# The mixer of a decoder layer: query units between the key units, both compressor networks as two column tiles

## The chip, the cores and the metric

One Trainium2 chip, all 8 cores. Each core computes 64 of the 512 tokens and runs the same program; the cores don't exchange anything. The metric is the device time of the slowest core in microseconds (us).

## What is computed

One decoder layer for a sequence of 512 tokens, width 1024, float32. A first SwiGLU network of width 2816, a layer norm, then the mixer, a second norm, a second SwiGLU and a third norm. The mixer, which the change touches, cut short:

```python
h = modulate(x, sh2, sc2) @ w_mix_in
qa, kv_lat, qi, ki, wi, qb, kv6, gb, gm = split(h)
# A: indexer picks 128 keys by sum_h wi*relu(qi.ki); attention of 8 heads over them,
#    k, v = split(rms_norm(kv_lat) @ w_kv_up)
# B: kc, vc, ks, vs, kw, vw = split(kv6); keys and queries get rotary angles
#    k_cmp, v_cmp = silu(blocks(kc) @ w1_k) @ w2_k, silu(blocks(vc) @ w1_v) @ w2_v
#    compressed + selected + window attention, weighted by sigmoid(gb)
merged = sigmoid(gm_a) * (ya @ w_br_a) + sigmoid(gm_b) * (yb @ w_br_b)
x = layer_norm(ALPHA * x + g2 * (merged @ w_mix_out))
```

## The kernel before

**The stream.** Nearly all weights come as 192 units of 128x1024 float32 (512 KB) in one tensor `stream`, in the order of `NAMES` (`stream_units`). SP (the DMA queue) issues them in that order. `buffers` works out ahead, for each unit, its buffer of 4 KB a partition and which earlier unit must be done with it. There are 12 buffers at first; `MORE_RAW` opens more at fixed units, on memory that earlier stages no longer need: `hidden` (3) and `xa` (4) around the norm ahead of the mixer, which makes 19; `inputs` (10), 20 units behind `kv vw`, on `u_hi` and `u_lo`, the mixer's input in two parts; `sources` (4), `tmp` (4) and `merged` (1) later. At the first unit of such a group SP waits for what lies there: for `inputs`, that `kv vw` is done (L384).

**Two kinds of products.** Keys and values are needed for all 512 tokens on every core: a `kv` unit is 24 matmuls of 512 columns (`unit`, L521 to L523) with weights and input each split in a high part (made by ScalarE, `hi_until`, L876) and a low part (by VectorE, L1179, or for `kc`, `vc`, `vs`, `vw` by GpSimd, L475). Queries, gates and everything behind attention are needed for the core's own 64 tokens only: `own_pair` (L544) takes two units, the 64 tokens being the stationary side, and puts them side by side in the lower and upper 64 rows of one bank. In the profile a float32 matmul is two records.

**The mixer's order.** Each engine's program is written by hand and runs in order. TensorE: `small` and `lat` together (L615 to L617), `ks`, two `qi` units (L533), `kw`, a turn of the index queries (L550), `kc`, `vc`, the four indexer logits (L645, two banks, so the third waits for the first ReLU), `vs`, `vw`, four pairs `qb`/`qa` (L544), the expansion of the latent keys and values (L653, L655), turning of the values (L661), the two compressor networks one after the other (L676, each 16 products of 64 stationary columns into rows 0 to 63 of a bank of its own, the turn of the query rows L555 in between), turning of their hidden rows (L686), then gate pairs between the compressor's second layers and the attention items (L731 scores, L752 turns, L770 values). A `kv` unit waits until the one two before it has been evacuated (`kv_evac`), as they alternate between banks 0 and 1.

ScalarE empties each bank (`kv_copy`; a key unit is one whole copy and four of quarter size, which swap halves for the rotary sum), ahead of which it makes the high part of the unit three further on (`ahead`). The two ReLUs that TensorE waits for come behind `kv_copy("vc")`. VectorE rotates keys and queries, sums the ReLUs, and picks 128 of 512 keys in 16 rounds of max and replace (`top_round`). GpSimd makes low parts and then the two compressor inputs (`compress_input`, L495, 8 instructions each).

Of the kernel before, what the change touches and what calls it, by code (L numbers as in the profile page):

```python
# [24 lines left out]
ACT = mybir.ActivationFunctionType  # L25
# [39 lines left out]
GATES_AT = 15  # L65
# [4 lines left out]
def stream_units():  # L70
# [94 lines left out]
def decoder_layer(nc, x_t, c_row, w_ada_t, vecs, consts, rope_tab, small_w, ln_rows, stream, out):  # L165
    ctx = ExitStack()
    with ctx:
# [74 lines left out]
        hid = [at(f"hid{t}", 92 + t, [2 * CW, CHID]) for t in range(2)]  # L242
# [3 lines left out]
        gates = at("gates", 96, [P, 2, W])  # L246
        pt = [at(f"pt{i}", 48 + 4 * i, [P, 2, KT, P]) for i in range(2)]
        v_a = at("v_a", 56, [P, KT, HD])
        v_sw = [at(f"v_sw{i}", 57 + 2 * i, [P, KT, 2, HD]) for i in range(2)]
        k_a = at("k_a", 61, [P, S])  # L250
# [105 lines left out]
        KV_BANK = {"small": 0, "lat": 1, "ks": 0, "kw": 1, "kc": 0, "vc": 1, "vs": 0, "vw": 1}  # L356
# [80 lines left out]
        def _(pool):  # L437
# [39 lines left out]
            for n in ("kc", "vc", "vs", "vw"):  # L477
                unit_lo(U[("kv", n)])

            def compress_input(t):  # L480

                src, done = (kc, vc)[t], 8 * t
                if t == 0:
                    pool.wait_ge(key_roped, 3)
                else:
                    pool.wait_ge(kv_evac, KV_NTH["vc"])
# [12 lines left out]
            for t in range(2):  # L499
                compress_input(t)  # L500
# [3 lines left out]
        def _(pe):  # L504
# [125 lines left out]
            kv_unit("kw")  # L630
# [20 lines left out]
            pe.wait_ge(kvn_ready, 1)  # L651
            pe.wait_ge(relu_done, NI)
            mm(bank[6][:, :], smw[:, M_WK:M_WV], kvl[:, :], start=True, stop=True).then_inc(kv_up_done, 1)  # L653
            for t in range(KT):
                last = mm(bank[7][:, t * HD:(t + 1) * HD], kvl[:, t * P:(t + 1) * P], smw[:, M_WV:M_PEK], start=True, stop=True)  # L655
            last.then_inc(kv_up_done, 1)

            pe.wait_ge(kv_evac, 8)
# [996 lines left out]
```

## Time and profile before

| | |
|---|---|
| time, 2 runs | 630.92 and 638.4 us, median 634.66 |
| the profiled execution | 630.39 us; span of its slowest core (core 3) 628.6 us |
| spans of the 8 cores | 621.2 to 628.6 us |
| granted TensorE clock, mean | 0.978 to 0.985 of full |
| TensorE busy | 581.5 us, 93% of the span |
| VectorE, ScalarE, GpSimd busy | 53%, 33%, 7% |
| DMA | 143.67 MB, mean 229 GB/s |

The table is read with care: matmuls are pipelined and their ends modelled, so 93% is not 93% of TensorE's peak, and a share over the whole span is a mean over stages with different limits. The first network and the norm take the span to 413 us, the mixer from there to about 530, its output and the second network the rest. Rows carry the time from the span's start, the duration, engine and line, and in brackets the idle time before and who ended it.

### The profile page before, as it was taken

How to read it: one execution, taken by the hardware profiler on the slowest of the kernel's cores; microseconds unless marked ns; L12 is line 12 of the kernel's file. 1: busy time of each engine (PE TensorE's matmuls, PEld its weight loads, DVE VectorE, ACT ScalarE, POOL GpSimd, SP SyncE). 2: the span in 40 equal slices, each digit the busy share in tenths (PEclk: the TensorE clock that was granted, in tenths of full speed). 3: DMA queues.
4: the chain of work that ended last, by engine and by line, in shares of the span. 5: the costliest groups of instructions: out<-in, count | busy, mean ns of one | idle time of the engine just before them, and what ended most of it. 6: DMA issues, size and time to landing. Idle time of an engine off the chain costs nothing.

```text
span 628.6 us, 6930 instructions; the slowest of 8 cores (621.2 to 628.6 us)
## 1 busy us (share of the span) xinstructions
PE 581.5 (93%) x2673; PEld 405.6 (65%) x2673; DVE 332.7 (53%) x526; ACT 204.9 (33%) x316; POOL 41.1 (7%) x46
## 2 busy tenths in 40 slices
PE   2989999999999999999999997589999999799885
PEld 1867788888888888888888784468655354333321
DVE  2767456656556666655656586944894731201002
ACT  3344542222322232222322335657243544211100
POOL 0000100000000000000000002643330000000000
PEclk9999999999999999999999999699999999899998
DMA  7999934955676567666674234066189999999992
GB/s 199 349 305 323 322 138 159 299 167 180 226 233 224 181 230 235 193 236 219 221 241 162 99 120 173 11 201 202 33 256 328 338 319 326 341 179 358 343 356 118
DMA packets 40228, 143.67 MB, mean 229 GB/s; under 512 B 4610, under 2 KB 4866, under 8 KB 40068
## 3 DMA queue, kind: packets, MB, share of 16 engines
q1 hardware_dynamic: 40196, 143.23, 70.3%
q8 instruction: 21, 0.34, 0.2%
q14 instruction: 11, 0.09, 0.1%
HBM read 142.95 MB, written 0.26 MB: 228 GB/s over the span
## 4 chain that ended last, share of the span: by engine, by line
PE 75%; DMA 8%; DVE 4%; ACT 2%; issue 2%; DVEq 0%; ACTq 0%
PE bank L521 18%; PE bank L523 18%; PE bank L522 18%; PE bank L544 10%; DMA raw<-stream 6%; DMA raw_sources<-stream 3%; PE bank L676 2%; PE bank L752 1%; PE bank L731 1%; PE bank L770 1%; ACT w_hi L876 1%; DVE xa L1326 1%; PE bank L615 1%; PE bank L617 1%; PE bank L616 1%
## 5 line engine op out<-in xcount | busy, mean ns | idle before, releaser
L1179 DVE TENSOR_TENSOR w_lo<-raw,w_hi 128x1024 fp32r<-128x1024 f32 x72 | 88.0, 1225 | 125.2 <-ACT w_hi L876 125.2
L876 ACT ACTIVATE w_hi<-raw 128x1024 fp32r<-128x1024 f32 x76 | 80.1, 1057 | 179.5 <-PE bank L523 175.3
L521 PE MATMUL bank<-u_hi,w_hi 128*128 128x512 f32 x336 | 131.6, 392 | 3.2 <-ACT tmp L876 2.4
L522 PE MATMUL bank<-u_lo,w_hi 128*128 128x512 f32 x336 | 130.8, 389 | 0.0
L523 PE MATMUL bank<-u_hi,w_lo 128*128 128x512 f32 x336 | 130.7, 389 | 0.0
L1202 DVE SCALAR_TENSOR_TENSOR ada<-ada,c_act 128x1024 f32<-128x1024 f32 x72 | 86.2, 1218 | 7.2 <-ACT c_act L923 7.2
L521 PEld LDWEIGHTS bank<-u_hi,w_hi 128*128 128x128 f32 x336 | 63.1, 188 | 18.4 <-ACT tmp L876 2.9
L522 PEld LDWEIGHTS bank<-u_lo,w_hi 128*128 128x128 f32 x336 | 63.1, 188 | 13.2 <-issue 0.2
L523 PEld LDWEIGHTS bank<-u_hi,w_lo 128*128 128x128 f32 x336 | 63.1, 188 | 13.2
L521 PE MATMUL bank<-h_hi,w_hi 128*128 128x512 f32 x176 | 69.1, 392 | 1.2 <-DVE h_lo L1259 1.1
L523 PE MATMUL bank<-h_hi,w_lo 128*128 128x512 f32 x176 | 68.5, 389 | 0.0
L522 PE MATMUL bank<-h_lo,w_hi 128*128 128x512 f32 x176 | 68.5, 389 | 0.0
L521 PEld LDWEIGHTS bank<-h_hi,w_hi 128*128 128x128 f32 x176 | 33.0, 188 | 10.0 <-DVE h_lo L1259 2.4
L523 PEld LDWEIGHTS bank<-h_hi,w_lo 128*128 128x128 f32 x176 | 33.0, 188 | 6.9
L522 PEld LDWEIGHTS bank<-h_lo,w_hi 128*128 128x128 f32 x176 | 33.0, 188 | 6.7
L453 POOL TENSOR_TENSOR xa<-xa,tmp 128x512 f32<-128x512 f32 x8 | 11.4, 1456 | 317.0 <-ACT tmp L876 317.0
L544 PE MATMUL bank<-raw,us 128*64 128x512 f32 (+1 forms) x108 | 30.6, 588 | 1.6 <-DMA raw<-stream 1.2
L571 PE MATMUL bank<-u_hi,w_hi 128*128 128x512 f32 x64 | 18.3, 432 | 11.8 <-ACT w_hi L876 11.8
L876 ACT ACTIVATE h_hi<-tmp 128x512 fp32r<-128x512 f32 x22 | 13.9, 633 | 37.5 <-DVE tmp L1255 37.5
L575 PE MATMUL bank<-u_lo,w_hi 128*128 128x512 f32 x64 | 25.2, 393 | 0.0
L576 PE MATMUL bank<-u_hi,w_lo 128*128 128x512 f32 x64 | 25.1, 393 | 0.0
L571 PEld LDWEIGHTS bank<-u_hi,w_hi 128*128 128x128 f32 x64 | 12.6, 205 | 18.0 <-ACT w_hi L876 15.5
(268 smaller groups left out, 635.1 us busy)
## 6 DMA issues: line engine op xcount, KB each, us to landing
raw<-stream SPq DMA_DIRECT2D x117, 512.0 KB, 9.2
ada<-w_ada_t SPq DMA_DIRECT2D x72, 512.0 KB, 5.6
raw_inputs<-stream SPq DMA_DIRECT2D x30, 512.0 KB, 19.1
raw_xa<-stream SPq DMA_DIRECT2D x14, 512.0 KB, 18.8
raw_hidden<-stream SPq DMA_DIRECT2D x12, 512.0 KB, 18.6
raw_sources<-stream SPq DMA_DIRECT2D x10, 512.0 KB, 19.2
raw_tmp<-stream SPq DMA_DIRECT2D x8, 512.0 KB, 17.8
xa<-x_t SPq DMA_DIRECT2D x8, 256.0 KB, 9.2
```

Of the source, the lines that this page charges most:

```text
L453: tt(xa[:, k, :], xa[:, k, :], tmp[2][:, :], ALU.subtract).then_inc(centred, 1)
L521: mm(psum[:, :], hi[:, w], x_hi[:, k, :], start=k == 0, stop=False)
L522: mm(psum[:, :], hi[:, w], x_lo[:, k, :], start=False, stop=False)
L523: last = mm(psum[:, :], lo[:, w], x_hi[:, k, :], start=False, stop=k == count - 1)
L544: last = mm(psum[rows_of(half), :w], x[:, k, :], raw[SLOT[u]][:, j * w:(j + 1) * w], start=k == 0, stop=k == chunks - 1)
L571: mm(bank[j][:, :], hi[:, cols[j]], u_hi[:, k, :], start=k == 0, stop=False)
L575: mm(bank[j][:, :], hi[:, cols[j]], u_lo[:, k, :], start=False, stop=False)
L576: last = mm(bank[j][:, :], lo[:, cols[j]], u_hi[:, k, :], start=False, stop=k == DC - 1)
L676: last = mm(bank[3 - t][:2 * CW, :CHID], cmp_in[t][:, l, :, :].rearrange("p g i -> p (g i)"), raw[SLOT[u]][:, j * CHID:(j + 1) * CHID], st ...
L876: return nc.scalar.activation(to, of, ACT.Copy, scale=scale)
L1179: tt(lo[:, :], raw[SLOT[u]][:, :], hi[:, :].bitcast(F32), ALU.subtract).then_inc(lo_ready, 1)
L1202: nc.vector.scalar_tensor_tensor(out=w, in0=w, scalar=1.0, in1=c_act[:, :], op0=ALU.mult, op1=ALU.mult, accum_out=mod[:, a:a + 1]).then_in ...
```

## The change

- The order of the stream: `ks`, `qi`, `kc`, two pairs of queries, `vc`, two pairs, `kw`, `vs`, `vw`, then the compressor's units, alternating between the two networks. TensorE follows the same order; the logits come behind `kw`, the turn of the query rows and the expansion behind `vs`, ahead of `vw`.
- `KV_BANK`: the key units lie in four banks (0, 1, 3, 6) in place of two; the logits use banks 0 and 1, the expansion 2 and 6.
- The compressor networks are written to one bank, the first network's products to rows 0 to 63, the second's to rows 64 to 127, product by product in turn. One SiLU on 128 rows takes the place of two on 64, two transposes the place of two turns of two products each.
- ScalarE, VectorE and GpSimd follow: ScalarE empties `kw` just ahead of the ReLUs, and the query parts (`q_f`) ahead of the expansion; VectorE rotates `kc` and the query rows ahead of the top-k; GpSimd makes `vw`'s low part between the two compressor inputs.
- The gate pairs stay where they were among the attention items. `gates` becomes two tensors, and the first gate's sigmoid moves behind the last copy of attention (`y_move(0)`). Some buffers move (`pt`, `v_a`, `k_a`, `v_sw`).

The core of the diff:

```diff
     names += [("kv", "small"), ("kv", "lat")]
     names += [("kv", "ks")] + [("qi", i) for i in range(2)]
-    names += [("kv", n) for n in ("kw", "kc", "vc", "vs", "vw")]
-    names += [(n, i) for i in range(4) for n in ("qb", "qa")]
-    names += [("w1", t, i) for t in range(2) for i in range(4)]
+    names += [("kv", "kc")] + [(n, i) for i in range(2) for n in ("qb", "qa")]
+    names += [("kv", "vc")] + [(n, i) for i in range(2, 4) for n in ("qb", "qa")]
+    names += [("kv", n) for n in ("kw", "vs", "vw")]
+    names += [("w1", t, i) for i in range(4) for t in range(2)]
...
-        KV_BANK = {"small": 0, "lat": 1, "ks": 0, "kw": 1, "kc": 0, "vc": 1, "vs": 0, "vw": 1}
+        KV_BANK = {"small": 0, "lat": 1, "ks": 6, "kc": 0, "vc": 1, "kw": 6, "vs": 3, "vw": 0}
...
-            for n in ("kc", "vc", "vs", "vw"):
+            for n in ("kc", "vc", "vs"):
                 unit_lo(U[("kv", n)])
...
-            for t in range(2):
-                compress_input(t)
+            compress_input(0)
+            unit_lo(U[("kv", "vw")])
+            compress_input(1)
...
             def kv_unit(name):
-                if KV_NTH[name] > 2:
-                    pe.wait_ge(kv_evac, KV_NTH[name] - 2)
                 unit(U[("kv", name)], bank[KV_BANK[name]], u_hi, u_lo)
+            def query_pair(i):
+                own_pair(U[("qb", i)], U[("qa", i)], bank[2], us, i, DC)
+            def gate_pair(m, i):
+                own_pair(U[("gm", m, i, 0)], U[("gm", m, i, 1)], bank[7], us, i, DC)
             kv_unit("ks")
             pe.wait_ge(us_ready, 1)
             for i in range(2):
                 own_unit(U[("qi", i)], bank[2], us, i, DC, NI * HD)
-            kv_unit("kw")
+            pe.wait_ge(kv_evac, KV_NTH["small"])
+            kv_unit("kc")
             pe.wait_ge(strip_ready, 1)
             turn_halves(bank[4], strip[0], 2).then_inc(strip_turned, 1)
             mm(bank[5][:, :P], small2[:, :], ident, start=True, stop=True).then_inc(small_turned, 1)
+            pe.wait_ge(kv_evac, KV_NTH["lat"])
             mm(bank[3][:, :], ones_r[:, :], kvsq[:, :], start=True, stop=True).then_inc(ms_done, 1)
-            kv_unit("kc")
+            query_pair(0)
+            query_pair(1)
             kv_unit("vc")
+            query_pair(2)
+            query_pair(3)
+            pe.wait_ge(kv_evac, KV_NTH["ks"])
+            kv_unit("kw")
             pe.wait_ge(q_roped, 1)
             pe.wait_ge(ki_dup, 1)
             for h in range(NI):
                 rows = slice((h % 2) * HD, (h % 2 + 1) * HD)
-                if h >= 2:
+                if h < 2:
+                    pe.wait_ge(kv_evac, KV_NTH[("kc", "vc")[h]])
+                else:
                     pe.wait_ge(relu_done, h - 1)
-                mm(bank[6 + h % 2][:T, :], q_i[rows, h // 2, :], ki2[rows, :], start=True, stop=True).then_inc(logits_done, 1)
-            for n in ("vs", "vw"):
-                kv_unit(n)
+                mm(bank[h % 2][:T, :], q_i[rows, h // 2, :], ki2[rows, :], start=True, stop=True).then_inc(logits_done, 1)
+            pe.wait_ge(kv_std, 1)
+            kv_unit("vs")
+            pe.wait_ge(kvn_ready, 1)
+            pe.wait_ge(q_rows_roped, 1)
+            turn(bank[4], strip[1], range(HC)).then_inc(strip_turned, 1)
+            mm(bank[2][:, :], smw[:, M_WK:M_WV], kvl[:, :], start=True, stop=True).then_inc(kv_up_done, 1)
+            pe.wait_ge(kv_evac, KV_NTH["kw"])
+            for t in range(KT):
+                last = mm(bank[6][:, t * HD:(t + 1) * HD], kvl[:, t * P:(t + 1) * P], smw[:, M_WV:M_PEK], start=True, stop=True)
+            last.then_inc(kv_up_done, 1)
+            pe.wait_ge(relu_done, NI)
+            kv_unit("vw")
+            pe.wait_ge(kv_evac, KV_NTH["vs"])
+            pe.wait_ge(cmp_in_ready, 16)
             for i in range(4):
-                own_pair(U[("qb", i)], U[("qa", i)], bank[2], us, i, DC)
...
+                for j in range(4):
+                    l = 4 * i + j
+                    for t in range(2):
+                        if j == 0:
+                            ready(U[("w1", t, i)])
+                        last = mm(bank[3][rows_of(t), :CHID], cmp_in[t][:, l, :, :].rearrange("p g i -> p (g i)"),
+                                  raw[SLOT[U[("w1", t, i)]]][:, j * CHID:(j + 1) * CHID], start=l == 0, stop=l == CL2 - 1)
+                        if j == 3:
+                            last.then_inc(units_done, 1)
+            pe.wait_ge(kv_evac, KV_NTH["vw"])
             for n in range(2):
                 for t in range(KT):
-                    last = nc.tensor.transpose(bank[n][:, t * P:(t + 1) * P], v_t[n][:, t * P:(t + 1) * P], ident)
+                    last = nc.tensor.transpose(bank[1 - n][:, t * P:(t + 1) * P], v_t[n][:, t * P:(t + 1) * P], ident)
                 last.then_inc(v_turned, 1)
-            for t in range(2):
-                if t == 0:
-                    pe.wait_ge(kv_std, 1)
-                else:
-                    pe.wait_ge(q_rows_roped, 1)
-                    turn(bank[4], strip[1], range(HC)).then_inc(strip_turned, 1)
-                pe.wait_ge(cmp_in_ready, 8 * (t + 1))
-                for i in range(4):
-                    u = U[("w1", t, i)]
-                    ready(u)
-                    for j in range(4):
-                        l = 4 * i + j
-                        last = mm(bank[3 - t][:2 * CW, :CHID], cmp_in[t][:, l, :, :].rearrange("p g i -> p (g i)"),
-                                  raw[SLOT[u]][:, j * CHID:(j + 1) * CHID], start=l == 0, stop=l == CL2 - 1)
-                    last.then_inc(units_done, 1)
-            for t in range(2):
-                pe.wait_ge(hid_ready, t + 1)
-                if t == 0:
-                    pe.wait_ge(q_roped, 3)
-                else:
-                    pe.wait_ge(small_read, 3)
-                for hc in range(2):
-                    last = mm(bank[4 + t][:, hc * 2 * CW:(hc + 1) * 2 * CW], hid[t][:, hc * P:(hc + 1) * P],
-                              ident[:2 * CW, :2 * CW], start=True, stop=True)
-                last.then_inc(hid_turned, 1)
-            def gate_pair(m, i):
-                if i == 0:
-                    if m:
-                        pe.wait_ge(kv_up_read, 2)
-                    else:
-                        pe.wait_ge(gate_read, 1)
-                own_pair(U[("gm", m, i, 0)], U[("gm", m, i, 1)], bank[7], us, i, DC)
-            gm = [(m, i) for m in (1, 0) for i in range(4)]
-            gate_pair(*gm.pop(0))
+            pe.wait_ge(q_roped, 3)
+            pe.wait_ge(hid_ready, 1)
+            for hc in range(2):
+                last = nc.tensor.transpose(bank[4][:, hc * P:(hc + 1) * P], hid[:, hc * P:(hc + 1) * P], ident)
+            last.then_inc(hid_turned, 1)
+            gate_pair(1, 0)
             pe.wait_ge(hid_read, 1)
+            pe.wait_ge(kv_up_read, 2)
             for hc in range(2):
                 last = mm(bank[6][:, :2 * CW], w2k[:, hc, :], hid_k[:, hc, :], start=hc == 0, stop=hc == 1)
             last.then_inc(cmp_made, 1)
             pe.wait_ge(hid_read, 3)
+            pe.wait_ge(small_read, 3)
             for hc in range(2):
                 last = mm(bank[5][:, :HD], hid_v[:, hc, :, :].rearrange("p a i -> p (a i)"), w2v[:, hc, :],
                           start=hc == 0, stop=hc == 1)
             last.then_inc(cmp_made, 1)
-            gate_pair(*gm.pop(0))
+            gate_pair(1, 1)
...
+            kv_copy("kc")
             act.wait_ge(strip_turned, 1)
             swap(q_turn[:, :, :], turned_part(bank[4], 2), P).then_inc(q_swapped, 1)
...
-            kv_copy("kw")
             act.wait_ge(ms_done, 1)
             nc.scalar.activation(kvsq[:, :], bank[3][:, :], ACT.Sqrt, bias=eps[:, :]).then_inc(kv_std, 1)
-            kv_copy("kc")
             kv_copy("vc")
+            kv_copy("kw")
             for h in range(NI):
                 act.wait_ge(logits_done, h + 1)
                 if h >= 2:
                     act.wait_ge(acc_done, h - 1)
-                nc.scalar.activation(tmp[6 + h % 2][:T, :], bank[6 + h % 2][:T, :], ACT.Relu).then_inc(relu_done, 1)
+                nc.scalar.activation(tmp[6 + h % 2][:T, :], bank[h % 2][:T, :], ACT.Relu).then_inc(relu_done, 1)
             kv_copy("vs")
-            kv_copy("vw")
...
             act.wait_ge(strip_turned, 2)
             for side in range(2):
                 copy(q_f[1 - side][:, :, :], turned_part(bank[4], HC, side)).then_inc(q_roped, 1)
-            for t in range(2):
-                act.wait_ge(units_done, U[("w1", t, 3)] + 1)
-                nc.scalar.activation(hid[t][:, :], bank[3 - t][:2 * CW, :CHID], ACT.Silu).then_inc(hid_ready, 1)
+            act.wait_ge(kv_up_done, 2)
+            act.wait_ge(acc_done, NI)
+            copy(tmp[6][:, :], bank[2][:, :])
+            swap(tmp[7], bank[2], P).then_inc(kv_up_read, 1)
+            copy(v_a[:, :, :], bank[6][:, :KT * HD].rearrange("p (t d) -> p t d", t=KT)).then_inc(kv_up_read, 1)
+            kv_copy("vw")
...
+            act.wait_ge(units_done, U[("w1", 1, 3)] + 1)
+            nc.scalar.activation(hid[:, :], bank[3][:, :CHID], ACT.Silu).then_inc(hid_ready, 1)
+            for n in range(2):
+                act.wait_ge(v_turned, n + 1)
+                copy(v_sw[n][:, :, :, :], bank[1 - n][:, :].rearrange("p (t g d) -> p t g d", t=KT, g=2)).then_inc(v_read, 1)
...
-            lo_until(U[("kv", "kw")])
...
+            lo_until(U[("kv", "kw")])
             rotate_key("ks", roped[0][:, :])
+            rotate_key("kc", kc[:, :])
             rotate_index_queries()
...
+            rotate_query_rows()
             rotate_key("kw", roped[1][:, :])
...
-            rotate_key("kc", kc[:, :])
-            top_round()
-            top_round()
-            top_round()
-            while rounds[0] < 9:
-                top_round()
-            rotate_query_rows()
```

## Rows read from the trace of the kernel before

**Rows 1.** The page, the span in 40 slices of 15.7 us: DMA bandwidth.
```profile
GB/s 199 349 305 323 322 138 159 299 167 180 226 233 224 181 230 235 193 236 219 221 241 162 99 120 173 11 201 202 33 256 328 338 319 326 341 179 358 343 356 118
```
**Rows 2.** Table by stretches: busy us (count) by engine, granted clock, DMA share, GB/s.
```profile
454.00:456.00 2.00, 2.00 (x10) 1.50 (x8) 1.90 (x5) 0.00 (x0) 1.84 (x3) 1.00 0.00 0
458.00:548.00 90.00, 85.88 (x563) 42.00 (x561) 43.49 (x108) 37.55 (x87) 4.12 (x6) 0.98 1.00 326
542.00:544.00 2.00, 1.74 (x7) 0.72 (x7) 1.10 (x4) 1.34 (x5) 0.00 (x0) 0.50 0.93 317
566.00:600.00 34.00, 31.30 (x140) 10.85 (x138) 3.51 (x8) 5.09 (x10) 0.00 (x0) 1.00 1.00 349
```
**Rows 3.** Timeline of TensorE near the end: start, us, line; wait before it.
```profile
580.93 2.63 PE L544 MATMUL bank<-raw,us 128*64 128x512 f32 x8 [0.24 <-DMA raw<-stream]
...
589.06 0.61 PE L544 MATMUL bank<-raw_inputs,hs 128*64 128x512 f32 x1
```
**Rows 4.** End of the chain that ended last: start, us, what.
```profile
602.65 16.44 DMA raw_sources<-stream
619.13 1.95 PE bank L544 x6
```
**Rows 5.** Timeline of SP's queue, 413 to 463 us: DMA issues.
```profile
413.40 27.05 SPq L405 DMA_DIRECT2D raw<-stream  x9
456.26 6.54 SPq L405 DMA_DIRECT2D raw_inputs<-stream  x10
```
**Rows 6.** Waits of SP's queue: us in total, times, longest.
```profile
SPq L405 <- PE bank L523: 15.7, 1, 15.7
```
**Rows 7.** The chain of waits through the mixer, 423 to 484 us.
```profile
423.80 0.43 PE bank L521
...
429.46 0.44 PE bank L550 x4
...
456.22 7.02 PE bank L544 x32
463.24 1.06 PE bank L653 x2
464.30 0.84 PE bank L655 x8
...
466.01 7.05 PE bank L676 x32
473.06 0.59 PE bank L555 x4
...
480.70 1.12 PE bank L686 x8
481.82 1.87 PE bank L544 x8
```
**Rows 8.** Timeline of TensorE: two waits on ScalarE in the mixer.
```profile
416.14 0.50 PE L521 MATMUL bank<-u_hi,w_hi 128*128 128x512 f32 x1 [2.44 <-ACT tmp L876]
...
443.57 1.55 PE L645 MATMUL bank<-ki,q_i 64*64 64x512 f32 x4 [0.67 <-ACT tmp L1029]
```
**Rows 9.** Timeline of ScalarE: emptying `kw`; the first two ReLUs.
```profile
432.09 2.99 ACT L876 ACTIVATE tmp<-bank 128x512 f32<-128x512 f32 x5
...
442.93 1.07 ACT L1029 ACTIVATE tmp<-bank 64x512 f32<-64x512 f32 x2 [0.40 <-PE bank L645]
```
**Rows 10.** Timeline of GpSimd: a low part; the first compressor input.
```profile
437.71 2.39 POOL L475 TENSOR_TENSOR w_lo<-raw,w_hi 128x1024 fp32r<-128x1024 f32 x1 [3.05 <-ACT w_hi L876]
449.75 6.39 POOL L495 TENSOR_TENSOR cmp_in<-kc,smw 64x248 f32<-64x248 f32 x8 [9.64 <-DVE kc L1336]
```
**Rows 11.** Timeline of VectorE: the mask; its next work.
```profile
478.06 0.68 DVE L1420 TENSOR_TENSOR mask_a<-acc,con 64x512 bf16<-64x512 f32 x1
487.03 0.36 DVE L1425 TENSOR_TENSOR cmp_s<-bank,con 128x64 f32<-128x64 f32 x2 [8.28 <-PE bank L781]
```

More of the change, by code:

```diff
@@ L241, in decoder_layer @@
         ys = [at(f"ys{m}", 88 + m, [P, HC, T]) for m in range(2)]
-        hid = [at(f"hid{t}", 92 + t, [2 * CW, CHID]) for t in range(2)]
+        hid = at("hid", 92, [P, CHID])
         hid_k = at("hid_k", 94, [P, 2, 2 * CW])
@@ L245, in decoder_layer @@
         kcmp = at("kcmp", 95.5, [P, 2 * CW])
[L246 to L250, printed above, removed]
+        gates = [at("gate_b", 96, [P, W]), at("gate_a", 104, [P, W])]
+        pt = [at(f"pt{i}", 48 + 8 * i, [P, 2, KT, P]) for i in range(2)]
+        v_a = at("v_a", 52, [P, KT, HD])
+        k_a = at("k_a", 53, [P, S])
+        v_sw = [at(f"v_sw{i}", 60 + 2 * i, [P, KT, 2, HD]) for i in range(2)]
         m_a = at("m_a", 48, [P, W])
@@ L483, in compress_input @@
                 if t == 0:
-                    pool.wait_ge(key_roped, 3)
+                    pool.wait_ge(key_roped, 2)
                 else:
@@ L651, in _ @@
[L651 to L658, printed above, removed]
+                mm(bank[h % 2][:T, :], q_i[rows, h // 2, :], ki2[rows, :], start=True, stop=True).then_inc(logits_done, 1)
@@ L775, in _ @@
             pe.wait_ge(cmp_read, 1)
-            pe.wait_ge(hid_read, 1)
-            pe.wait_ge(hid_ready, 2)
+            pe.wait_ge(hid_read, 3)
+            pe.wait_ge(hid_ready, 1)
             for half in range(2):
@@ L790, in _ @@
                     nc.tensor.transpose(bank[3][:, P:2 * P], cmp_p[:, :, :].rearrange("p a i -> p (a i)"), ident).then_inc(cs_turned, 1)
-                if gm and i % 2:
-                    gate_pair(*gm.pop(0))
+                if i % 2 and i // 2 < 6:
+                    n = 2 + i // 2
+                    if n == 4:
+                        pe.wait_ge(gate_read, 1)
+                    gate_pair(1 - n // 4, n % 4)
                 if 0 <= i - TURN_LAG < N_ITEMS:
@@ L797, in _ @@
                     values(j // 2)
-            assert not gm
             for m in (1, 0):
@@ L1037, in _ @@
                 nc.scalar.activation(gate_sw[rows, :, :], gates_of[rows, 1:, :, o], ACT.Sigmoid).then_inc(small_read, 1)
-            act.wait_ge(kv_up_done, 2)
-            act.wait_ge(acc_done, NI)
-            copy(tmp[6][:, :], bank[6][:, :])
-            swap(tmp[7], bank[6], P).then_inc(kv_up_read, 1)
-            copy(v_a[:, :, :], bank[7][:, :KT * HD].rearrange("p (t d) -> p t d", t=KT)).then_inc(kv_up_read, 1)
-            for n in range(2):
-                act.wait_ge(v_turned, n + 1)
-                copy(v_sw[n][:, :, :, :], bank[n][:, :].rearrange("p (t g d) -> p t g d", t=KT, g=2)).then_inc(v_read, 1)
             act.wait_ge(strip_turned, 2)
@@ L1049, in _ @@
                 copy(q_f[1 - side][:, :, :], turned_part(bank[4], HC, side)).then_inc(q_roped, 1)
[L1050 to L1052 removed]
+            act.wait_ge(kv_up_done, 2)
[9 more added lines that the diff above has]
+                copy(v_sw[n][:, :, :, :], bank[1 - n][:, :].rearrange("p (t g d) -> p t g d", t=KT, g=2)).then_inc(v_read, 1)
             act.wait_ge(hid_turned, 1)
[L1054 to L1055 removed]
+            turned = bank[4][:, :2 * P].rearrange("p (h t g i) -> p h t g i", h=2, t=2, g=2)
+            copy(hid_k[:, :, :].rearrange("p h (g i) -> p h g i", g=2), turned[:, :, 0, :, :]).then_inc(hid_read, 1)
             for n in range(2):
[L1057 to L1058 removed]
+                copy(hid_v[:, :, n:4:2, :], turned[:, :, 1, :, :]).then_inc(hid_read, 1)
             act.wait_ge(cmp_made, 1)
@@ L1089, in gate_sigmoid @@
             def gate_sigmoid(m):
-                nc.scalar.activation(gates[:, m, :], gates[:, 1, :] if m else bank[7][:, :], ACT.Sigmoid).then_inc(gates_ready, 1)
+                nc.scalar.activation(gates[m][:, :], gates[1][:, :] if m else bank[7][:, :], ACT.Sigmoid).then_inc(gates_ready, 1)
             for i in range(N_ITEMS + VALUE_LAG):
@@ L1095, in _ @@
                     act.wait_ge(units_done, U[("gm", 1, 3, 1)] + 1)
-                    copy(gates[:, 1, :], bank[7][:, :]).then_inc(gate_read, 1)
+                    copy(gates[1][:, :], bank[7][:, :]).then_inc(gate_read, 1)
                 if 0 <= i - TURN_LAG < N_ITEMS:
@@ L1468, in _ @@
                 dve.wait_ge(gates_ready, 2 - m)
-                step(tt((m_a, m_b)[m][:, :], bank[0 if m else 2][:, :], gates[:, m, :], ALU.mult))
+                step(tt((m_a, m_b)[m][:, :], bank[0 if m else 2][:, :], gates[m][:, :], ALU.mult))
             tt(m_a[:, :], m_a[:, :], m_b[:, :], ALU.add).then_inc(m_gated, 1)
```

20 lines of the change are left out of this document (7 added, 13 removed).

## The prediction

> **What bounds the kernel now.** I read the page's 40 slices first. The reader is to look at the bandwidth line [rows 1]: after a nearly empty slice (11 GB/s, at 393 to 409 us) and another (33 GB/s, at 440 to 456 us) it stays above 250, with one dip to 179, until the last slice. The stretch table sharpens this [rows 2]: from 458 to 548 us the DMA engines are busy for their full share at 326 GB/s, from 566 to 600 again at 349 GB/s, while at 454 to 456 they move nothing. Next I read TensorE's own rows at the end [rows 3] and the chain that ended last [rows 4]: TensorE meets its first late weights at 580.93 us, the last unit is issued at about 602.65 and lands 16.44 us later, and six last matmul records and the closing norm follow it. The 22 units of the last product take TensorE from 589 to 621 us, 32 us, though at 1.87 us for a pair of units [rows 7] they need 20.6. So TensorE has some 11 us of slack at the end and the stream of weights has none. **The end of the kernel is the end of the stream.** Work that TensorE saves in the mixer is worth nothing by itself; it counts where it lets a transfer start sooner.
>
> Where does the stream stand still last? In SP's rows [rows 5]: nine units are issued from 413.40 to 440.45, then SP waits 15.7 us for a matmul of L523 [rows 6], and ten units into `raw_inputs` follow at 456.26. That wait is the one at the unit where `inputs` opens (L384): the ten buffers lie on `u_hi` and `u_lo`, free only when `kv vw`, the last unit that reads them, is done. Until then 19 buffers serve. The number of units loaded by then is therefore fixed: the position of `vw` in the stream plus 19. From 456 us on the stream is never empty again.
>
> So my sum has two terms: how many more units are in place when `vw` ends, and how much later `vw` ends.
>
> **Term one, the order of the stream.** Before, `vw` is the seventh unit after `ks`; eight units (`qb` and `qa`) come after it. Now these eight lie ahead of it, so U[("kv","vw")] is 8 higher and so is the unit at which `inputs` opens (97 before, 105 now). When `vw` ends, 8 more units have been loaded, if their buffers came free in time: they do, since the query units are consumed in pairs from about 428 us, and the last of the 21 units from 84 to 104 is issued when `vw`'s low part is made, at some 442 us (below); at 1.61 us a unit all are in by about 451. A unit is 524288 bytes; at 326 GB/s that is 1.608 us, and 8 of them 12.9 us of streaming no longer to be done after the hole. With 349 GB/s it would be 12.0.
>
> On the rate: the row for 566 to 600 us shows 349 GB/s with all cores streaming [rows 2]. The Trainium skill (DMA: Bandwidth & Descriptors, Specifications) puts the HBM limit of one core at about 358 GB/s, and by that the stream can't run faster when TensorE does; this speaks against a gain from the compressor. The trace agrees, 349 beside 358. By that figure 8 units would be 11.7 us and the gain below 2.2 us instead of 3.4, an estimate from the page.
>
> **Term two, when `vw` ends.** Before: 456.15 us. Step by step:
> - `ks` goes to bank 6 and needn't wait until ScalarE has emptied bank 0. The wait was 2.44 us [rows 8]: minus 2.44. Its low part has long been made, so nothing else holds it.
> - The four query pairs, 32 matmul records in 7.02 us [rows 7], move ahead of `vw`: plus 7.02.
> - The turn of the query rows (0.59) and the two key-value expansions (1.06 + 0.84) move ahead of it too [rows 7]: plus 2.5.
> - The logits. ScalarE's order is now: empty `kw`, then the four ReLUs. `kw` now ends directly ahead of the logits; emptying it takes 2.99 us and the first ReLU 0.6 (two took 1.07) [rows 9], so the third logit can start 3.6 us after `kw`. The first two take 1.1, so TensorE idles 2.5 us, where it idled 0.67 [rows 8]: plus 1.85. Queued behind it are `vs`, the expansions and `vw`; DVE's sums come after its rotation of `kw`, and with them the top-k. Bounds: below, no stall (the ReLUs come in time, minus 0.67); above, the third logit waits for DVE's sum as well, 2 us of rotation more.
> - Key units that stood back to back are now apart. In the trace two units back to back need 11.1 us (from 443.57 + 1.55 to 456.22 [rows 7, 8]); each one that starts after other matmuls is about 0.2 dearer (`kw`, from 423.80 to 429.46, took 5.66 [rows 7]). Three more such starts: plus 0.6. Below it is 0, above 1.2.
> - Does something else hold a unit? `vw`'s low part is now made by POOL after the first compressor input. `kc` is emptied and rotated by about 434 us, the input takes 6.39 us and the low part 2.39 [rows 10]: ready at about 443, `vw` needs it at 460. The other low parts are nearer but have over 10 us each. Query rows: DVE rotates them at about 441 us, and they are turned at 457. The work that hides both is `kw` and `vs`; without it they would cost some 2 us each. The table of ScalarE is not changed on the way. The other edits of buffers (`pt`, `k_a`, `v_sw`, `gates`, `hid`) cost nothing: the same instructions with other addresses.
>
> Sum: 456.15 - 2.44 + 7.02 + 2.5 + 1.85 + 0.6 = 465.7 us. `vw` ends 9.5 us later.
>
> **The gain.** 12.9 - 9.5 = 3.4 us; the bounds of the stall and of the starts give 465.7 - 2.5 - 0.6 = 462.6 (gain 6.5) and 468.3 (gain 0.8). The break-even is 469.1: later than that, the new order is slower.
>
> **What lies behind `vw`.** The compressor: before, 32 records of 256 columns take 7.05 us for each of the two networks (the row shows one, the other is alike) [rows 7]. As two column tiles side by side they should go at the rate of the pairs (`own_pair`, also two column tiles, 512 columns): 7.02 us for 32 records is 0.22 a record, so 0.11 at half the columns, 7.0 us for both: minus 7.1. Bounds: minus nothing if the tiles don't run beside each other, minus 7.1 if they do; the nearest row, the pairs, speaks for all of it. The hidden turn becomes two transposes in place of eight records, minus 0.8 of 1.12. Work that is only moved ahead of `vw` cancels here, so TensorE reaches the compressed scores at 487 - 2.44 + 1.85 + 0.6 - 7.1 - 0.8 = 479.1 us, 7.9 sooner. DVE is the one that comes late. `kw` ends at 465.7 less 5.1 (logits), 5.65 and 5.65 (`vs`, `vw`) and 2.5, so at 446.8; emptied 3 us later, rotated in 2 more, and the four sums and the causal mask take 3.4: the top-k starts at 455 where it started at 447.6, but is no longer cut by the rotations of `kc` and the query rows (4.3 us). Its end, 478.74 before [rows 11], moves to about 482. Before, DVE had waited 8.28 us for the compressed scores [rows 11]; now the scores wait about 3 us for DVE, and attention begins 5 us sooner, not 8. TensorE idles meanwhile: in the stretch after its pause of some 4 us ahead of the last networks its granted clock was 0.50 [rows 2], the 1.2 GHz level, which would cost attention 2 us at most. None of this reaches the end, by the slack above. If the slack were gone, these 5 us would be the gain.
> SP waits at `sources` for the rotated `k_a`, at about 475; by then ten units issued at 465.7 have 4 left in flight, so the stream doesn't run dry. The gate changes (sigmoid behind `y_move(0)`) put about 2.5 us (a table load and two activations) on ScalarE beside the branch products, which take 6.9 us: nothing. Without that cover, 2.5.
>
> **Rivals.**
> - *Forecast* (0.60): the stream binds, 3.4 us sooner.
> - *TensorE's saving comes through* (0.12): all 7.9 us. It needs a stream that isn't the bound. For it: TensorE is busy 93% and heads the chain. Against it: [rows 3, 4]. It can't give 2%, 12.7 us.
> - *Nothing moves* (0.13): the hole only moves from 440-456 to 451-466 and the 8 units ahead are worth as much as `vw`'s delay: within 1 us of before. For it: both terms are near 10.
> - *Slower* (0.15): one mechanism, TensorE stalled ahead of `vw`, at the logits behind ScalarE's emptying of `kw`. Every us there is a us of stream. From 3.4 us more than my 2.5 it decides; at 8.5 us of stall it gives 2.6 us slower, and for 2% slower it would take 18.6. For it: ScalarE's and DVE's orders are by hand, and several units change place in both. Against it: all but one of the waits I followed have 10 us to spare.
>
> **The numbers.** The profiled execution has a span of 628.6 and 630.39 us in all. The sum gives 625.2 and 627.0. The median of the two runs shown is 634.66 (630.92 and 638.4), 4.3 above the profiled one; over all three the mean is 633.2, and 3.4 less is 629.8. I take that: 629.8. The rivals give 625.3, 633.2 and 635.8 on that scale. The range reaches from the profiled scale with the gain of 6.5 and a little more to the slower rival: 622 to 636. A measurement of this kernel tells about 2% from no change, 12.7 us; my cases reach neither side. What is left for a stream that I misread: faster 0.05, same 0.89, slower 0.06.
>
> **What would show it.** A first unit into `raw_inputs` at 465.7 (right within 3 us); no DMA from about 451 to there; `ks` without its wait; TensorE idle 2.5 us inside the logits; both compressor networks together in 7.0 us; DVE late at the compressed scores; 326 GB/s after; the last unit landing 3.4 us sooner. Wrong would be: TensorE without waits for the stream at the end, `vw` later than 469, or a hole in the stream after 466 us.

## The result, and the profile after

| | before | changed |
|---|---|---|
| median of all runs | 631.48 us (36 runs) | 628.87 us (37 runs) |
| profiled execution: span, and its time | 628.6, 630.39 us | 628.0, 629.85 us |

The ratio is 0.9957 [0.9941, 0.9973]: 2.7 us faster, against 3.4 forecast. Executions in which one die ran at a lower clock, or that took over 1.5% longer than the fastest of their kernel, are left out of every ratio here and of the times given for the experiments. Two executions of before that do count, 637.85 and 637.96 us, lie over 4 us above all the others that count; without them the gain would be 2.1 us. The changed kernel measured again (`e8_changed`) gave 0.9962 [0.9948, 0.9976], 2.4 us. The forecast's 3.4 us is a ratio of 0.9946 and lies inside the first interval, so the total alone doesn't tell it from 2.7; the parts do.

The page of the changed kernel, bandwidth in 40 slices of 15.7 us; it answers to [rows 1]:

```profile
GB/s 264 278 329 334 336 120 191 245 182 234 187 235 234 203 207 228 231 171 234 234 268 100 101 134 167 1 263 207 234 38 307 333 339 315 332 241 341 349 356 48
```

The stream still has its two empty slices, 1 GB/s and 38 GB/s, and after the second one it doesn't stop. The hole is not gone, it has moved. The timeline of SP's queue shows by how much (core 3, as in all views here that name no other; [rows 5] answers to it):

```profile
382.78 0.33 SPq L375 DMA_DIRECT2D cs_tab<-rope_tab  x1
...
410.13 28.47 SPq L405 DMA_DIRECT2D raw<-stream  x12
439.52 1.53 SPq L405 DMA_DIRECT2D raw_hidden<-stream  x3
441.10 1.02 SPq L405 DMA_DIRECT2D raw_xa<-stream  x2
466.59 7.29 SPq L405 DMA_DIRECT2D raw_inputs<-stream  x10
```

The same queue in the kernel before, one row that is needed as a common start:

```profile
384.96 0.33 SPq L375 DMA_DIRECT2D cs_tab<-rope_tab  x1
```

SP's wait in the changed kernel, which was 15.7 us [rows 6]:

```profile
SPq L405 <- PE bank L524: 24.4, 1, 24.4
```

The last unit ahead of `raw_inputs` is issued at 442.1 us, and then SP waits 24.4 us for `vw`. One core says little of 3 us, since the cores and executions reach the mixer at different times: this one starts it 2.2 us earlier than the one shown of before (382.78 against 384.96). So I measured each core from its own start of the mixer, the load of `cs_tab`, to its first unit into `raw_inputs`, and from there to the store of the output, and took means over the eight cores:

| mean of 8 cores, us | to `raw_inputs` | from there to the output | sum |
|---|---|---|---|
| before | 71.6 | 166.5 | 238.0 |
| changed | 82.4 | 153.6 | 236.0 |
| difference | +10.8 | -12.9 | -2.0 |
| changed, a second execution (`e8_changed`) | 81.4 | 153.6 | 235.0 |

These are the two terms of the prediction. Term one came out as forecast, 12.9 (12.8 in the second execution); term two at 10.8 (9.8) in place of 9.5. A sum from one execution is good to 1 or 1.5 us, no better: two executions of the kernel with `ks` in its own bank (below) gave 237.0 and 235.5. The reason why term two is larger stands in TensorE's timeline (compare [rows 7, 8]):

```profile
445.09 1.08 PE L658 MATMUL bank<-ki,q_i 64*64 64x512 f32 x4
448.86 2.45 PE L658 MATMUL bank<-ki,q_i 64*64 64x512 f32 x4 [2.70 <-ACT tmp L1028]
...
458.72 0.60 PE L556 MATMUL bank<-con,strip 128*128 128x128 f32 x4
...
466.49 1.95 PE L681 MATMUL bank<-raw_xa,cmp_in 128*64 128x256 f32 x16
468.27 5.35 PE L681 MATMUL bank<-raw,cmp_in 128*64 128x256 f32 x48
```

The pause inside the logits is 2.70 us (forecast 2.5). But the second pair of logits then takes 2.45 us instead of 1.55, and `vs` behind it 7.4 us (451.31 to 458.72) instead of 5.5. The table by stretches has the clock (busy us and count of PE, weight load, VectorE, ScalarE, GpSimd; then granted clock, DMA share, GB/s; [rows 2] answers to it):

```profile
448.00:450.00 2.00, 1.14 (x3) 0.57 (x4) 1.74 (x3) 1.27 (x3) 0.00 (x0) 0.61 1.02 274
450.00:452.00 2.00, 2.00 (x5) 0.67 (x3) 1.79 (x4) 1.01 (x2) 0.00 (x0) 0.50 0.55 199
452.00:454.00 2.00, 2.00 (x7) 1.52 (x6) 1.83 (x4) 0.17 (x1) 0.00 (x0) 0.50 0.01 4
454.00:456.00 2.00, 2.00 (x8) 1.57 (x7) 1.93 (x4) 0.00 (x0) 0.00 (x0) 0.68 0.00 0
...
458.00:468.00 10.00, 10.00 (x56) 7.61 (x57) 9.55 (x20) 7.62 (x16) 0.00 (x0) 1.00 0.01 2
...
490.00:548.00 58.00, 53.88 (x374) 25.02 (x370) 15.95 (x43) 22.78 (x50) 0.00 (x0) 0.94 1.01 333
566.00:600.00 34.00, 31.43 (x133) 11.88 (x134) 2.31 (x7) 4.50 (x9) 0.00 (x0) 0.92 1.01 342
```

From the pause on the granted clock is 0.50, the 1.2 GHz level, until about 455 us, all of it ahead of `vw`. Core 2 of the same execution has the same pause and no fall; its row in the same table:

```profile
452.00:454.00 2.00, 2.00 (x9) 1.52 (x9) 1.79 (x4) 1.18 (x2) 0.00 (x0) 1.00 0.65 266
```

From the first matmul of `ks` to the last of `vw` core 2 takes 51.40 us and the other seven 52.98 to 54.20; the mean of eight is 53.34, so the fall costs 1.9 us on average and up to 2.8. In `e8_changed` seven cores fell as well, each for 1.6 us, 1.4 on average. The kernel before takes 39.65 to 39.70 on six of its cores and 41.3 on two, 0.4 on average. On undisturbed cores the way is 51.40 - 39.70 = 11.7 longer; less the 2.44 us wait ahead of `ks` that is gone, 9.3, where the prediction had 9.5.

The end, in the chain that ended last, is the stream as before [rows 4]:

```profile
565.51 17.21 DMA raw<-stream
582.72 19.21 DMA raw_inputs<-stream
...
602.14 16.32 DMA raw_sources<-stream
618.46 0.04 issue
618.50 1.95 PE bank L545 x6
```

### The profile page after: what moved, and what is told of

Same layout as the page of the kernel before. It is cut to its first block, busy times and chain, and to the rows that moved or that the text cites. A ratio compares the mean times of both kernels' runs of the same rounds, so it can differ in the third digit from the quotient of the medians.

```text
span 628.0 us, 6915 instructions; the slowest of 8 cores (618.2 to 628.0 us)
## 1 busy us (share of the span) xinstructions
PE 580.6 (92%) x2667; PEld 404.4 (64%) x2667; DVE 333.7 (53%) x526; ACT 204.8 (33%) x315; POOL 41.9 (7%) x46
## 4 chain that ended last, share of the span: by engine, by line
PE 75%; DMA 10%; DVE 4%; ACT 2%; issue 2%; SPq 1%; DVEq 0%; ACTq 0%
PE bank L522 18%; PE bank L523 18%; PE bank L524 18%; PE bank L545 10%; DMA raw_inputs<-stream 3%; DMA raw<-stream 3%; DMA raw_sources<-stream 3%; DMA xa<-x_t 2%; PE bank L681 1%; PE bank L751 1%; PE bank L730 1%; PE bank L769 1%; PE bank L616 1%; DVE xa L1323 1%; PE bank L617 1%
## 5 line engine op out<-in xcount | busy, mean ns | idle before, releaser
L876 ACT ACTIVATE w_hi<-raw 128x1024 fp32r<-128x1024 f32 x73 | 77.1, 1058 | 175.1 <-PE bank L524 170.6
L522 PEld LDWEIGHTS bank<-u_hi,w_hi 128*128 128x128 f32 x336 | 63.6, 189 | 18.0 <-issue 3.6
L545 PE MATMUL bank<-raw,us 128*64 128x512 f32 (+1 forms) x136 | 33.0, 586 | 1.1 <-DMA raw<-stream 0.8
L545 PEld LDWEIGHTS bank<-raw,us 128*64 128x64 f32 x136 | 11.0, 145 | 18.0 <-issue 15.0
```

Of the source, the lines that this page charges most:

```text
L522: mm(psum[:, :], hi[:, w], x_hi[:, k, :], start=k == 0, stop=False)
L545: last = mm(psum[rows_of(half), :w], x[:, k, :], raw[SLOT[u]][:, j * w:(j + 1) * w], start=k == 0, stop=k == chunks - 1)
L876: return nc.scalar.activation(to, of, ACT.Copy, scale=scale)
```

## The experiments

Diffs are against the changed kernel unless said. The theory: the end is the end of the stream; what TensorE does ahead of `vw` moves it, what it does behind doesn't, and the 8 units ahead are worth 12.9 us. `e1` to `e4` ran together, `e5` to `e8`, and `e9` to `e12`.

**Work ahead of `vw`, and the same work behind it.** Twelve matmul records into a bank that nothing reads at the time.

```diff
+            for _ in range(6):
+                mm(bank[7][:, :], ones_r[:, :], cs_tab[:, 0, :], start=True, stop=True)
             kv_unit("vw")
```

> The changed kernel with six matmuls more (128x512 float32 into the idle bank 7, 0.86 us each, 5.2 us in all) directly ahead of vw. Nobody reads their result. Theory (stream): all 5.2 us reach the end; against a change that was 2.7 us faster than before, 2.5 us slower than before. Rival (TensorE's chain is the end): the same 2.5 us slower. It tells the two apart together with the next run only.

> The same six matmuls directly behind vw, ahead of the compressor. Theory (stream): SP has been released, TensorE has slack, VectorE is late at the compressed scores anyway: no cost, 2.7 us faster than before like the changed kernel. Rival (TensorE's chain): 5.2 us dearer, 2.5 us slower than before.

Ahead: 634.90 us; behind: 628.20. The filler takes 5.4 us by its rows and makes the way from `ks` to `vw` 5.15 us longer (56.55 against 51.40, on the cores whose clock stayed at 1.00). TensorE's timeline in `e3_work_behind`, core 2:

```profile
466.29 5.31 PE L673 MATMUL bank<-cs_tab,ones_r 128*128 128x512 f32 x12
```

and SP's queue on the same core:

```profile
466.49 5.63 SPq L405 DMA_DIRECT2D raw_inputs<-stream  x10
```

The same work costs 6.7 us more on one side of `vw` than on the other, where it costs nothing that shows (628.20 beside the changed kernel's 628.87, from other executions). This shows the bound. The first term moved by 87.8 - 81.3 = 6.5 us. Of that 5.15 is the filler and 0.7 the clock, which fell further in the profiled execution of `e2_work_ahead` (1.9 us on average from `ks` to `vw`, against 1.2 in `e3_work_behind`); the last 0.6 is open.

**The compressor one after the other.**

```diff
-    names += [("w1", t, i) for i in range(4) for t in range(2)]
+    names += [("w1", t, i) for t in range(2) for i in range(4)]
...
-            for i in range(4):
-                for j in range(4):
-                    l = 4 * i + j
-                    for t in range(2):
...
+            for t in range(2):
+                for i in range(4):
...
+                    for j in range(4):
+                        l = 4 * i + j
```

> The changed kernel with its compressor networks one after the other again (still in rows 0 to 63 and 64 to 127 of one bank, units in that order). TensorE takes 14.1 us for them in place of 7.1. Theory (stream): at most 0.5 us from the changed kernel, so 2.2 to 2.7 us faster than before; attention starts about 4 us later than in the changed kernel, and the last unit lands when it did. Rival (the compressor is where the gain comes from): 7.0 us dearer, 4.3 us slower than before.

TensorE's timeline, core 2; the two networks take 13.2 us in place of 7.1:

```profile
468.25 3.67 PE L681 MATMUL bank<-raw_xa,cmp_in 128*64 128x256 f32 x16
471.76 9.72 PE L681 MATMUL bank<-raw,cmp_in 128*64 128x256 f32 x48
```

629.46 us, 1.3 above `e3_work_behind`, and with its lowest run at 627.99. 6.1 us more on TensorE give about 1.3, and the means by core give none (sum 236.0, as the changed kernel). The rival (TensorE's saving comes through) wanted 7. That it is exactly nothing this pair doesn't show; the next one does.

**The column tiles alone, in the kernel before.** Both networks into one bank, `w1` units alternating, the turn of the query rows ahead of both; everything else as before.

```diff
-            for t in range(2):
...
-                        last = mm(bank[3 - t][:2 * CW, :CHID], cmp_in[t][:, l, :, :].rearrange("p g i -> p (g i)"),
...
+            for i in range(4):
+                for j in range(4):
+                    l = 4 * i + j
+                    for t in range(2):
...
+                        last = mm(bank[3][rows_of(t), :CHID], cmp_in[t][:, l, :, :].rearrange("p g i -> p (g i)"),
```

> The kernel before with the compressor alone changed: both networks as column tiles of one bank, their units alternating, the turn of the query rows ahead of them; vw, the banks of the key units and the query units stay. Theory (stream): TensorE is 7 us sooner behind vw and nobody gains from it: within 0.7 us of before. Rival (the compressor is where the change's gain comes from): 2.7 us faster than before or more, up to 7.

Ratio 0.9996 [0.9982, 1.0009]. The compressor's part of the change is worth nothing that shows in the time, and by the interval 1.1 us at most.

**`ks` into its own bank, in the kernel before.**

```diff
-        KV_BANK = {"small": 0, "lat": 1, "ks": 0, "kw": 1, "kc": 0, "vc": 1, "vs": 0, "vw": 1}
+        KV_BANK = {"small": 0, "lat": 1, "ks": 6, "kw": 1, "kc": 0, "vc": 1, "vs": 0, "vw": 1}
-                if KV_NTH[name] > 2:
+                if KV_NTH[name] > 3:
```

> The kernel before with one part of the change: ks in bank 6, so that it doesn't wait for ScalarE to empty bank 0. Theory (the end is the end of the stream, which starts anew when vw is done): vw and the first unit into raw_inputs come 2.4 us sooner, and so does the end: 2.4 us faster than before. Rival (the change's gain is the compressor's, and small waits of TensorE ahead of it are absorbed later): within 0.5 us of before.

> The kernel before with ks in bank 6 once more, since the runs of before scattered in its job. Theory (stream): 2.4 us faster than before; rival: within 0.5 us of before.

The first measurement gave 0.9832 [0.9778, 0.9887], but against times of before that scattered from 630.68 to 638.1 us, so nothing is concluded from it; the median of its own five was 628.06 us. The second gave 0.9964 [0.9945, 0.9983], 2.3 us faster for a wait of 2.44. `raw_inputs` opens 68.4 us after the mixer's start in both, 3.2 sooner than before. That is more than the wait: before, the clock fell in this very pause on two cores (0.4 us on the mean), and without the pause all eight of `e10_ks_bank_again` keep 1.00 from `ks` to `vw`. This one line is worth nearly as much as the whole change.

**SP held back by 8 units.** SP waits for `vw` eight units earlier than it must, which takes term one away and leaves all else.

```diff
-                if u == MORE_RAW["inputs"][0]:
+                if u == MORE_RAW["inputs"][0] - 8:
```

> The changed kernel with the stream held back by 8 units: SP waits for vw eight units ahead of the place where inputs opens, so that when vw is done as many units are in place as in the kernel before. TensorE's program is untouched. Theory (stream): 8 units of 1.61 us are to be streamed after the hole, 12.9 us dearer than the changed kernel, 10.2 us slower than before. Rival (the position of vw in the stream has nothing to do with the gain, which is TensorE's): within 1 us of the changed kernel, or dearer by a few us only as far as TensorE is held up.

> The changed kernel itself again, on the same chip as the three above, so that they can be compared with it directly. Every theory: 2.7 us faster than before, as measured.

SP's queue in `e7_hold`, core 2: the wait now lies inside the twelve `raw` units. The last three of them and the five below follow it before `raw_inputs`, eight in all.

```profile
412.16 55.53 SPq L405 DMA_DIRECT2D raw<-stream  x12
467.73 2.60 SPq L405 DMA_DIRECT2D raw_hidden<-stream  x3
470.38 1.27 SPq L405 DMA_DIRECT2D raw_xa<-stream  x2
```

639.54 us, ratio 1.0149 [1.0134, 1.0164]; the changed kernel on the same chip 627.47, 0.9962 [0.9948, 0.9976]. The 8 units are worth 12.1 us (in the mean sums 247.9 - 235.0 = 12.9, or 11.9 beside the first execution), against 12.9 by the prediction. Term one is shown.

**The pause at the logits filled.** Three matmuls that nobody needs, where TensorE stood idle.

```diff
+                    if h == 2:
+                        for _ in range(3):
+                            mm(bank[7][:, :], ones_r[:, :], cs_tab[:, 0, :], start=True, stop=True)
                     pe.wait_ge(relu_done, h - 1)
```

> The changed kernel with three matmuls more (128x512 float32, 0.86 us each, into the idle bank 7, read by nobody) in TensorE's pause between the second and the third logit. Theory (the pause lets the clock fall, and the low clock costs 2.7 us ahead of vw on most cores): the granted clock stays at 1.00 behind the logits, vw ends up to 2.7 us sooner although TensorE does more, and the end with it: about 2 us faster than the changed kernel, 4.5 us faster than before. Rival (the clock falls for another reason than the pause): no gain, 2.5 us faster than before.

TensorE's timeline, core 0:

```profile
448.84 2.84 PE L659 MATMUL bank<-cs_tab,ones_r 128*128 128x512 f32 x6
451.61 1.54 PE L661 MATMUL bank<-ki,q_i 64*64 64x512 f32 x4
458.68 0.60 PE L556 MATMUL bank<-con,strip 128*128 128x128 f32 x4
```

Its clock, same core, by stretches:

```profile
450.00:452.00 2.00, 2.00 (x5) 0.57 (x4) 1.03 (x2) 1.96 (x4) 0.00 (x0) 1.00 0.99 354
452.00:454.00 2.00, 2.00 (x8) 0.97 (x7) 1.86 (x4) 0.56 (x2) 0.00 (x0) 1.00 0.86 344
```

More work, and 4.2 us faster than before (0.9934 [0.9915, 0.9953]) where the change alone gives 2.7 or 2.4. All eight cores keep 1.00, and `ks` to `vw` takes 51.4 us on each, as on core 2 of the changed kernel. This shows that the pause is what let the clock fall, and that the fall is what made the way longer than the prediction's. `raw_inputs` opens at 80.6 us, 0.8 to 1.8 sooner than in the two executions of the changed kernel. How much of that the whole kernel gains isn't shown: the interval overlaps with both of the changed kernel's, and the sum of the means, 234.9, stands beside 236.0 and 235.0.

**The logits ahead of `kw`.** Then ScalarE has nothing to empty in front of the ReLUs; `kw` is emptied and rotated later.

```diff
-            kv_unit("kw")
...
                 mm(bank[h % 2][:T, :], q_i[rows, h // 2, :], ki2[rows, :], start=True, stop=True).then_inc(logits_done, 1)
+            kv_unit("kw")
```

> The changed kernel with the logits ahead of kw in place of behind it, and with them: ScalarE empties kw behind the ReLUs, VectorE rotates it after five rounds of the top-k. Theory (stream, and a clock that falls behind TensorE's pause at the logits): the pause of 2.7 us shrinks to 0.7, the granted clock stays at 1.00, vs takes 5.6 us again in place of 7.4, so vw ends some 4.7 us sooner and with it the end: 4.7 us faster than the changed kernel, 7.4 us faster than before. Rival (the low clock has another cause than the pause): the clock falls here too, and only 2.0 us are won, 4.7 us faster than before.

TensorE's timeline, core 0:

```profile
441.91 1.55 PE L655 MATMUL bank<-ki,q_i 64*64 64x512 f32 x4 [0.67 <-ACT tmp L1027]
```

624.20 us, 0.9910 [0.9896, 0.9923]: 5.7 us faster than before. The wait is back at 0.67, the clock stays at 1.00 on all cores, and the sum of the means is 232.3, 5.7 below before's 238.0. The changed kernel ran on the same chip (`e8_changed`, 627.47 us): beside it `raw_inputs` opens 3.4 us sooner (77.9 for 81.4) and the time is 3.3 us shorter. So what is saved ahead of `vw` arrives at the end in full. The expectation had 4.7 us beside the changed kernel and 7.4 beside before. It priced the clock's fall at 2.7 us, as on the cores where it was deepest; on the mean of the eight cores in `e8_changed` it was 1.4. That is 1.3 less, and 4.7 less 1.3 is 3.4.

**The compressor ahead of `vw` as well.** `e5` with the `w1` units and their product moved between the expansions and `vw` (ScalarE's SiLU moves ahead of `kv_copy("vw")` with them), so that 8 more units are loaded at the hole.

```diff
-    names += [("kv", n) for n in ("kw", "vs", "vw")]
-    names += [("w1", t, i) for i in range(4) for t in range(2)]
+    names += [("kv", n) for n in ("kw", "vs")]
+    names += [("w1", t, i) for i in range(4) for t in range(2)]
+    names += [("kv", "vw")]
```

> The last one with the eight compressor units and their product ahead of vw in the stream and on TensorE. TensorE does the same work. Theory (stream): vw ends 7.0 us later, but 8 units more (12.9 us of streaming) are in place by then, so the end comes 5.9 us sooner: about 13 us faster than before, less where the buffers come free too late. Rival (only how soon TensorE is done counts, the order of the stream does not): no change from the last one, 7.4 us faster than before, or slower, as raw_inputs opens 7 us later.

SP's queue, core 5:

```profile
442.73 18.69 SPq L406 DMA_DIRECT2D raw_xa<-stream  x4
461.47 4.68 SPq L406 DMA_DIRECT2D raw<-stream  x6
470.22 7.28 SPq L406 DMA_DIRECT2D raw_inputs<-stream  x10
```

Its stretch in the hole:

```profile
450.00:460.00 10.00, 10.00 (x62) 7.68 (x62) 9.62 (x20) 7.41 (x16) 0.02 (x1) 1.00 0.13 50
```

622.43 us, 0.9881 [0.9869, 0.9893], 7.5 us faster than before: the best version measured, but 13 was expected. `raw_inputs` opens 7.7 us later than in `e5` (85.6 for 77.9), as expected, but the way from there to the output is only 7.5 us shorter (146.8 for 154.3) and not 12.9; the profiled execution, 624.49 us, was among the longer ones. SP waits twice now; the first wait, 15.9 us for the compressor's product, lies inside the first row above. The units after `vw` lie in the ring of 19 buffers, and these come free only while the compressor's product runs, at 457 to 464 us; until then nothing can be loaded (share 0.13). The count of units ahead of `vw` was right and the buffers for them weren't there.

**Both at once.** From `e5`: the compressor between `kw` and `vs`, the expansions behind `vw`.

```diff
-    names += [("kv", n) for n in ("kw", "vs", "vw")]
-    names += [("w1", t, i) for i in range(4) for t in range(2)]
+    names += [("kv", "kw")] + [("w1", t, i) for i in range(4) for t in range(2)]
+    names += [("kv", n) for n in ("vs", "vw")]
```

> A version that is to beat both: the changed kernel with the logits ahead of kw, the compressor's units and product between kw and vs (in bank 7), and the turn of the query rows and the expansions behind vw. Theory (stream; what counts is how long the DMA engines stand still before vw is done): of the 16 us without transfers some 11 go, as buffers come free 2 by 2 from the compressor's units right after kw, and vw ends 2.5 us sooner than it would with the expansions ahead of it: about 12 us faster than before, 4.5 us faster than with the compressor between the expansions and vw. Rival (the position of the units is worth no more than the logits' move showed): 6 to 7.5 us faster than before.

TensorE's timeline, core 7:

```profile
449.56 3.67 PE L666 MATMUL bank<-raw_xa,cmp_in 128*64 128x256 f32 x32 [1.76 <-POOL cmp_in L495]
...
484.46 1.66 PE L729 MATMUL bank<-roped,q_f 64*64 64x512 f32 x8 [3.24 <-ACT tmp L1072]
```

0.9938 [0.9917, 0.9959], 3.9 us faster and not 12; only two executions stand behind this ratio. The hole did shrink: the DMA engines' idle time in the 68 us of the mixer is 16.4 us, mean of eight cores, against 24.2 in the changed kernel and 19.8 in `e5`. But TensorE now waits for GpSimd's compressor inputs and for attention's copies. Behind 440 us it waits for the stream 0.9 us in all on core 7, the fastest one, and on core 3, the slowest, not at all, where core 3 of the changed kernel waits 3.1 us. So TensorE seems to have used up its slack; that it is this which sets the end is argued from those waits, in a profiled execution that was longer (637.36 us) than those the ratio compares. It was not tried further.

## Why the prediction was right, and where it wasn't

- **What bounds the kernel**: right. 6.7 us for a filler of 5.4 us ahead of `vw` beside the same behind it; the column tiles alone 0.9996; and in `e5`, 3.4 us saved ahead of `vw` made the kernel 3.3 us faster.
- **Term one, 8 units for 12.9 us**: right. 12.9 in the mean of cores, 12.1 when taken away in `e7`. The streaming rate held (333 GB/s from 490 to 548, 326 in [rows 2]; 342 from 566 to 600, 349 in [rows 2]).
- **Term two, `vw` 9.5 us later**: the one term that was mis-sized, 10.8 (9.8 in the second execution) in place of 9.5. The step that failed is the one for the logits, "plus 1.85". The pause itself measured 2.70 for 2.5. What I left out is what a pause does to the work behind it: I asked that of the pause at attention and not of this one. The clock fell to half on seven of eight cores, 1.9 us on average (1.4 in the second execution); before had lost 0.4 of the same kind, which the sum, read from a core without a fall, didn't hold. The other steps of this term hold: 9.3 on the undisturbed core. The gain of 3.4 less 1.3 is 2.1; the sums say 2.0 and 3.0, the ratios 2.7 and 2.4.
- **`ks` without its wait**: right, -2.44; alone it gave 2.3 us.
- **No DMA from about 451 to 465.7**: the stream runs dry at about 451 and opens at 466.59.
- **The compressor in 7.0 us**: right, 466.49 to 473.6, 64 records. **What lies behind `vw`**: the scores were forecast to wait 3 us for VectorE; they waited 1. VectorE's mask and its next work, with no wait between:

```profile
480.18 0.68 DVE L1411 TENSOR_TENSOR mask_a<-acc,con 64x512 bf16<-64x512 f32 x1
480.79 0.34 DVE L1416 TENSOR_TENSOR cmp_s<-bank,con 128x64 f32<-128x64 f32 x2
```

  TensorE has the scores at about 479.9 us. This core starts the mixer 2.2 us sooner than the one the forecast was made from, so the 479.1 of the forecast is 476.9 here: the scores came 3 us later than forecast, mostly by the clock (2.8 on this core), and VectorE about 1. From the mixer's start this point lies at 98.0 us, and at 102.1 before: 4 us sooner (forecast 5), and `e9`, which takes away the compressor's 7 us alone, shows that time won behind `vw` doesn't reach the end. The clock fell ahead of `vw`, where it costs, and not at attention, where I had looked for it.
- **Rivals**: that nothing moves is excluded by the interval; that TensorE's saving comes through, by `e9`; the stall at the logits that decides was there, but as 0.2 us of wait and 1.4 to 1.9 us of clock beyond what was forecast, short of the 3.4 it needed.
- **The level**: 629.8 forecast, 628.87 measured. The three times of before that I started from gave a mean of 633.2, 1.8 above the median of 36 runs, and the gain was 0.8 smaller than forecast (2.6 between the medians): the two errors stand against each other and leave 0.9. That the level came so close is luck.

## What to carry to other kernels

Where a stream of weights sets the end, look for the last place where it stands still, and write the change as two numbers: units loaded when it starts again, and when that is. Before moving units ahead of such a point, count the buffers that are free by then, not only the places in the order (`e6`). Price a pause on TensorE's way to that point as the pause plus what the work behind it costs at half clock, and take the mean over the cores for that price, not the worst core (`e5`). If the pause can't be removed, fill it: with work that nobody needs in it, the clock stayed up on all eight cores (`e12`).

## What the runs showed of the hardware that I had not expected

The clock's answer to a pause differs between cores that do the same work. Of the kernel before, in its pause of 2.44 us ahead of `ks` [rows 8], two cores of eight fell (core 7 from 416, core 0 from 418 us) and six kept 1.00; core 7 in the table by stretches:

```profile
418.00:420.00 2.00, 2.00 (x6) 1.54 (x6) 1.97 (x2) 0.68 (x2) 2.00 (x1) 0.50 0.82 264
```

With 2.70 us at the logits seven of eight fell in the changed kernel and again seven in `e8_changed`; with the same pause it was six in `e2`, `e3` and `e7` and three in `e4`, 35 of 48 in all. With 0.67 us there (`e5`), none. From `ks` to `vw` a fall costs 1.6 us on some cores and 2.6 to 2.9 on others; before's two cost 1.6. Which core falls, and which of the two it pays, is open. Two column tiles of 64 columns side by side take 0.11 us a record of 256 columns where one alone takes 0.21: they do run beside each other, as the pairs of 512 columns do.
